# Second attention of a two-block transformer kernel: transposed output from stationary values, probabilities divided on GpSimd

## The edit

The values become the stationary operand and the transposed probabilities of four query heads move. Two key/value heads are multiplied in alternation, one into PSUM partitions 0 to 63 and one into 64 to 127, so the output is transposed already, and the transposes of the attention's output in `prep("wo")` fall away. A column of the output is then one token, so the sums cannot be divided out of it by partition; instead GpSimd multiplies the probabilities by the reciprocals of the sums before they are transposed. The rows of `w_o` are put in the new order on the host side of the slabs. The last group's transposes and the last value matmuls are put between the output projection's first steps.

```diff
+            # GpSimd
+            for k, (_, t, j) in enumerate(QK_PAIRS):
+                p = ar(QK_P, 2, 4, T)[:, k % 2]
+                pool.wait_ge(q_sums, k + 1)
+                nc.gpsimd.tensor_tensor(p, p, rr[:, t, 4 * j:4 * j + 4].unsqueeze(2).to_broadcast([P, 4, T]), ALU.mult).then_inc(p_norm, 1)
...
+            # VectorE
+            def turn_q(k):
+                _, t, j = QK_PAIRS[k]
+                dve.wait_ge(exp_done, Q_QK + k + 1)
+                nc.vector.reciprocal(rr[:, t, 4 * j:4 * j + 4], rs[:, t, 4 * j:4 * j + 4]).then_inc(q_sums, 1)
+            def copy_q(k):
+                dve.wait_ge(pT_ready, Q_QK + k + 1)
+                if k >= 2:
+                    dve.wait_ge(tr_done, 4 * PREPS.index("wo") + k // 2)
+                nc.vector.tensor_copy(gqa_pT(k), pall[:, 4:6, :].rearrange("p b s -> p (b s)")).then_inc(q_copied, 1)
+            for k in range(len(QK_PAIRS)):
+                most_q(k)
+                if k == 0:
+                    after_first()
+                else:
+                    turn_q(k - 1)
+                if k >= 2:
+                    copy_q(k - 2)
+                if k == 6:
+                    prep("wo", ts=(0,))
+            turn_q(7)
+            copy_q(6)
+            copy_q(7)
...
+            # TensorE
+            def probs_q(k):
+                pe.wait_ge(p_norm, k + 1)
+                if k:
+                    pe.wait_ge(q_copied, k)
+                p = ar(QK_P, 2, 4, T)[:, k % 2]
+                for u in range(4):
+                    for b in range(TT):
+                        c = u * T + b * P
+                        ins = nc.tensor.transpose(ps[4 + c // CH][:, c % CH:c % CH + P], p[:, u, b * P:(b + 1) * P], ident)
+                ins.then_inc(pT_ready, 1)
+            def values_q(k, v):
+                _, t, j = QK_PAIRS[k]
+                pe.wait_ge(q_copied, k + 2)
+                if t:
+                    pe.wait_ge(bank_free, st["wo"].f0 + 1 + j // 2)
+                for b in range(TT):
+                    for a in range(2):
+                        pT = gqa_pT(k + a).rearrange("p (u b s) -> p u b s", b=TT, s=P)[:, :, b, :]
+                        o = ps[6 + j // 2][64 * a:64 * a + 64, :].rearrange("p (u s) -> p u s", s=P)
+                        vc = 1280 + (j + a) * 64
+                        ins = nc.tensor.matmul(o, v[:, b, vc:vc + 64], pT, start=(b == 0), stop=(b == TT - 1))
+                ins.then_inc(tr_done, 1)
...
-            attention(QK_PAIRS, Q_QK, nat, started=1, first_values=lambda: pe.wait_ge(fill_done, 8), before_last=lambda: prep(xn, xn_ready, xn_at("qk_heads"), ts=(0,), pairs="wo"))
-            project_out(st["wo"], xn, xn_ready, xn_at("qk_heads"), lambda: mem_prep(1), first=False)
+            scores_q(1)
+            scores_q(2)
+            probs_q(0)
+            scores_q(3)
+            probs_q(1)
+            scores_q(4)
+            pe.wait_ge(fill_done, 8)
+            values_q(0, nat)
+            probs_q(2)
+            scores_q(5)
+            probs_q(3)
+            scores_q(6)
+            values_q(2, nat)
+            probs_q(4)
+            scores_q(7)
+            probs_q(5)
+            values_q(4, nat)
+            probs_q(6)
+            def last_pairs(at):
+                if at == (0, 0, 1):
+                    probs_q(7)
+                if at == (0, 1, 0):
+                    values_q(6, nat)
+                if at == (1, 0, 1):
+                    pe.wait_ge(bank_free, st["wo"].f0 + 4)
+                    mem_prep(1)
+            project_out(st["wo"], None, None, None, last_pairs, first=False)
```

More of the change, by code:

```diff
@@ L134 @@
 PREPS = ["hy_in", "hy_out", "ffn0", "gla", "gla_out", "ffn1", "qkv", "wo", "xq0", "xo0", "conv0", "xq1", "xo1", "conv1"]
-XNS = ["hy_heads", "gla_heads", "attn", "qk_heads", "xattn0", "x_heads0", "ffn0", "pool", "xattn1", "x_heads1", "ffn1", "final"]
+XNS = ["hy_heads", "gla_heads", "attn", "xattn0", "x_heads0", "ffn0", "pool", "xattn1", "x_heads1", "ffn1", "final"]
 XS = ["mix0", "ffn0", "mix1", "ffn1", "wo", "xo0", "conv0", "pool", "xo1", "conv1"]
@@ L258, in tr_bank @@
         def tr_bank(t, half, base=0, pairs=None):
-            return half if pairs in ("wo", "hy_out") and t == 0 else base + t + 2 * half
+            if pairs == "wo":
+                return 6 + half
+            return half if pairs == "hy_out" and t == 0 else base + t + 2 * half
         def pair(s, n):
@@ L317, in build @@
         pv_done = sem("pv_done")
-        half_out = sem("half_out")
+        q_sums = sem("q_sums")
+        p_norm = sem("p_norm")
+        q_copied = sem("q_copied")
         sq_done = sem("sq_done")
@@ L390, in ring @@
             return 2 if kind in ("x", "gqa") else 3
-        def heads(kind):
-            return 4 if kind == "gqa" else 2
         def score_bank(kind, slot, w):
@@ L411, in out_bank @@
                 return 6
-            if kind == "gqa":
-                return 6 + j // 2
             return 4 + 2 * t + j
@@ L692, in softmax @@
                         act.wait_ge(pT_ready, q - 1)
-                    for u in range(heads(kind)):
+                    for u in range(2):
                         sc = score_bank(kind, (q - q0) % ring(kind), w)
[L695 to L698, removed]
+                        ins = nc.scalar.activation(ar(pa, 2, 2, T)[:, q % 2, u, 0:w], sc[:, u, :], ACT.Exp,
+                                                   bias=nb[:, t, c + u:c + u + 1], accum_out=rs[:, t, c + u:c + u + 1])
                     ins.then_inc(exp_done, 1)
@@ L951, in _, with exps_q @@
             blocks(8, QK_FILLS, 4, (4,))
-            softmax(QK_PAIRS, Q_QK, None, lambda k: fill_out("F", 1) if k == 0 else None)
-            prep("wo", ts=(0,))
+            def exps_q(k):
+                _, t, j = QK_PAIRS[k]
+                q = Q_QK + k
+                act.wait_ge(nb_ready, q + 1)
+                if k >= 2:
+                    act.wait_ge(pT_ready, q - 1)
+                sc = score_bank("gqa", k % 2, T)
+                for u in range(4):
+                    h = 4 * j + u
+                    ins = nc.scalar.activation(ar(QK_P, 2, 4, T)[:, k % 2, u, :], sc[:, u // 2, u % 2, :], ACT.Exp, bias=nb[:, t, h:h + 1],
+                                               scale=qsc[:, t, 0, h:h + 1], accum_out=rs[:, t, h:h + 1])
+                ins.then_inc(exp_done, 1)
+            for k in range(len(QK_PAIRS)):
+                exps_q(k)
+                if k == 0:
+                    fill_out("F", 1)
+                if k == 6:
+                    prep("wo", ts=(0,))
             splits(st["fillF"], 1, 2)
@@ L1228, in post @@
                             dve.wait_ge(pv_done, q - 1)
[L1229 to L1233, removed]
+                        nc.vector.tensor_copy(ar(pbuf(kind)[1], 2, CH)[:, q % 2, 0:2 * w], ps[ring(kind) + q % 2][:, 0:2 * w]).then_inc(pT_copied, 1)
                 for q, (kind, t, j) in enumerate(pairs, q0):
@@ L1239, in softmax @@
                     sc = score_bank(kind, (q - q0) % ring(kind), w)
[L1240 to L1247, removed]
+                    nc.vector.tensor_reduce(nb[:, t, c:c + 2], sc, AX, ALU.max, negate=True).then_inc(nb_ready, 1)
                     if first and q == q0:
@@ L1620, in _, with most_q @@
             splits(st["fillF"], 0, 1)
-            def qk_heads(t, c):
-                dve.wait_ge(pv_done, Q_QK + 4 * t + 2 * c + 2)
-                step(nc.vector.reciprocal(rr[:, t, 8 * c:8 * c + 8], rs[:, t, 8 * c:8 * c + 8]))
-                sync()
-                heads_out(xn[:, t, c * CH:(c + 1) * CH], ps[out_bank("gqa", t, 2 * c)][:, :], 8 * c, 8, 64, t).then_inc(xn_ready if c else half_out, 1)
-            softmax(QK_PAIRS, Q_QK, lambda k: qk_heads(k // 4, k % 4 // 2) if k in (1, 3, 5) else None, after_first)
-            prep("wo", ts=(0,))
+            def most_q(k):
+                _, t, j = QK_PAIRS[k]
+                dve.wait_ge(scores_ready, Q_QK + k + 1)
+                most = mx[:, t, 4 * j:4 * j + 4]
+                step(nc.vector.tensor_reduce(most.rearrange("p (j u) -> p j u", u=2), score_bank("gqa", k % 2, T), AX, ALU.max))
+                sync()
+                nc.vector.tensor_tensor(nb[:, t, 4 * j:4 * j + 4], most, qsc[:, t, 1, 4 * j:4 * j + 4], ALU.mult).then_inc(nb_ready, 1)
+            def turn_q(k):
+                _, t, j = QK_PAIRS[k]
+                dve.wait_ge(exp_done, Q_QK + k + 1)
[5 more added lines that the diff above has]
+                nc.vector.tensor_copy(gqa_pT(k), pall[:, 4:6, :].rearrange("p b s -> p (b s)")).then_inc(q_copied, 1)
+            for k in range(len(QK_PAIRS)):
+                most_q(k)
+                if k == 0:
+                    after_first()
+                else:
+                    turn_q(k - 1)
+                if k >= 2:
+                    copy_q(k - 2)
+                if k == 6:
+                    prep("wo", ts=(0,))
+            turn_q(7)
+            copy_q(6)
+            copy_q(7)
             splits(st["fillF"], 1, 2)
```

(54 more changed lines are left out.)

## What the kernel has to compute

```python
def attend_block(q_blk):
    scores = jnp.einsum('bkgqd,bksd->bkgqs', q_blk, kt).astype(jnp.float32)
    p = jax.nn.softmax(scores, axis=-1).astype(vt.dtype)
    return jnp.einsum('bkgqs,bksd->bkgqd', p, vt)

o = lax.map(attend_block, qb)
o = o.transpose(1, 0, 4, 2, 3, 5).reshape(b, s, N_HEADS * HEAD_DIM)
return o @ w_o
```

## Baseline

| what | us |
|---|---|
| time, median of 3 | 1323.62 |
| the profiled execution's own time | 1324.57 |
| span of the profiled execution | 1322.8 |
| TensorE busy (PE) | 1299.8 (98%) |
| VectorE busy (DVE) | 915.3 (69%) |
| ScalarE busy (ACT) | 683.4 (52%) |
| GpSimd busy (POOL) | 97.5 (7%) |
| TensorE in the chain that ended last | 90% of the span |

### Its profile

One profiled execution on the slowest core, in us unless ns is written; L12 is line 12 of the kernel. 1 busy time (PEld: TensorE's weight loads), 2 busy tenths in 40 slices (PEclk: granted clock), 3 DMA queues, 4 the chain that ended last, 5 costly groups with the idle time before them and its releaser, 6 DMA issues.

```text
span 1322.8 us, 17783 instructions
## 1 busy us (share of the span) xinstructions
PE 1299.8 (98%) x7105; PEld 1117.1 (84%) x7105; DVE 915.3 (69%) x989; ACT 683.4 (52%) x817; POOL 97.5 (7%) x139
## 2 busy tenths in 40 slices
PE   9999999999999999999999999999999999999997
PEld 6878888888888888888888888888888888888885
DVE  5987755558567865556887664787777554677776
ACT  5664444445754444444655544566666543466663
POOL 3101000001330100000220100000001100000000
PEclk9999999999999999999999999999999999999999
DMA  9723655556443655554650633555557342355540
GB/s 344 298 96 126 204 192 190 190 191 228 162 158 104 246 192 191 190 191 174 251 179 3 223 128 142 193 191 191 190 191 253 145 160 107 148 191 191 190 161 32
DMA packets 36065, 235.56 MB, mean 178 GB/s; under 512 B 4136, under 2 KB 4512, under 8 KB 10016
## 3 DMA queue, kind: packets, MB, share of 16 engines
q1 hardware_dynamic: 30384, 217.07, 46.0%
q0 software_dynamic: 4608, 15.82, 3.6%
q10 hardware_dynamic: 1008, 1.77, 0.4%
HBM read 232.54 MB, written 2.10 MB: 177 GB/s over the span
## 4 chain that ended last, share of the span: by engine, by line
PE 90%; DVE 6%; ACT 2%; issue 1%; POOL 0%; DMA 0%; DVEq 0%; POOLq 0%; ACTq 0%
PE ps L1901 22%; PE ps L1895 12%; PE ps L1916 7%; PE ps L1917 7%; PE ps L1918 7%; PE ps L1778 4%; PE ps L1780 4%; PE ps L1779 4%; PE ps L1808 3%; PE ps L1810 3%; PE ps L1809 3%; PE ps L2152 2%; PE ps L1748 2%; DVE wl L1052 1%; PE ps L1837 1%
## 5 line engine op out<-in xcount | busy, mean ns | idle before, releaser
L1052 DVE TENSOR_TENSOR wl<-raw,wh 128x2048 fp32r<-128x2048 f32 x203 | 463.2, 2290 | 146.6 <-ACT wh L593 146.1
L593 ACT ACTIVATE wh<-raw 128x2048 fp32r<-128x2048 f32 x203 | 386.8, 1908 | 133.4 <-PE ps L1901 77.0
L1901 PE MATMUL ps<-xhl,wh 128*128 128x512 f32 x1376 | 328.2, 391 | 0.0
L1901 PEld LDWEIGHTS ps<-xhl,wh 128*128 128x128 f32 x1376 | 252.9, 188 | 48.9
L1895 PEld LDWEIGHTS ps<-xhl,wl 128*128 128x128 f32 x1376 | 176.0, 191 | 10.4 <-DVE wl L1052 3.1
L1895 PE MATMUL ps<-xhl,wl 128*128 128x256 f32 x1376 | 180.9, 284 | 2.4 <-DVE wl L1052 2.0
L1916 PE MATMUL ps<-wh,hh 128*128 128x512 f32 x432 | 168.4, 390 | 3.0 <-DVE hl L1345 3.0
L1917 PE MATMUL ps<-wl,hh 128*128 128x512 f32 x432 | 168.1, 389 | 0.0
L1918 PE MATMUL ps<-wh,hl 128*128 128x512 f32 x432 | 168.1, 389 | 0.0
L1916 PEld LDWEIGHTS ps<-wh,hh 128*128 128x128 f32 x432 | 81.1, 188 | 21.1 <-DVE hl L1345 3.7
L1918 PEld LDWEIGHTS ps<-wh,hl 128*128 128x128 f32 x432 | 81.1, 188 | 16.8
(11 more groups left out here) (269 smaller groups left out, 1754.8 us busy)
## 6 DMA issues: line engine op xcount, KB each, us to landing
raw<-in_w_slabs SPq DMA_DIRECT2D x203, 1024.0 KB, 4.8
raw<-in_w_slabs SPq DMA_DIRECT2D x4, 512.0 KB, 8.1
X<-in_x SPq DMA_DIRECT2D x2, 512.0 KB, 5.7
qk<-in_mem POOLq DMA_DIRECT2D x1, 1024.0 KB, 13.9
gains<-in_mem_norm POOLq DMA_DIRECT2D x2, 512.0 KB, 10.6
gains<-in_ln_mix_g POOLq DMA_DIRECT2D x2, 512.0 KB, 12.2
gains<-in_ln_mix_b POOLq DMA_DIRECT2D x2, 512.0 KB, 6.0
gains<-in_ln_ffn_g POOLq DMA_DIRECT2D x2, 512.0 KB, 4.3
```

Source lines behind the costliest of these rows:

```text
L593: nc.scalar.activation(wh[:, s % RING, :], raw[:, s % LOWS, :], ACT.Copy).then_inc(wh_ready, 1)
L1052: nc.vector.tensor_tensor(wl[:, s % LOWS, :], raw[:, s % LOWS, :], wh[:, s % RING, :].bitcast(F32), ALU.subtract)\
L1901: ins = nc.tensor.matmul(ps[bank + a], wa[:, kt, a * P:(a + 1) * P], xhl[:, kt, :, :], start=False, stop=(kt == KT - 1), skip_group_check= ...
```

## Expected

TensorE set the time before; the circle through GpSimd was to pace pairs at 3.45 us plus some 0.2 us. Projection start 4.0 us earlier, plus 0.8, minus 2.5, gains 2.3 us: 1321.3 us, range 1315.5 to 1327.5.

## Timing with the edit

The kernel needs nearly the same time, 0.16% more.

The changed kernel takes 1326.26 us (median of 16 runs, 1324.47 to 1327.42) against 1323.62 us before (16 runs, 1323.15 to 1325.06). The ratio of the runs is 1.0016, 95% interval 1.001 to 1.0023: about 2.1 us slower (the medians differ by 2.6 us). The profiled execution took 1326.58 us.

What follows compares the result with a forecast made beforehand.

Steps and rivals of the forecast that it cites:

- TensorE's work: Scores to output projection: 14.6 us of values and 1.9 us of transposes go, 7.0 us of f32 matmuls come in.
- GpSimd's multiply: Before each pair's transposes: GpSimd's 128x1024 multiply takes about 2.9 us, 23 us for eight pairs.
- The circle through GpSimd: Exponentials, reciprocal and handoffs, GpSimd, transposes, handoffs, with two probability buffers: 6.9 us for two pairs, 3.45 us each.
- TensorE's wait for the first divided probabilities: Before the first transposes of probabilities: TensorE waits some 4 us for GpSimd's first normed probabilities.
- The step that failed: In the circle of pairs: VectorE's order adds some 0.2 us to the 3.45 us of each pair.
- the output projection would start: End of the attention pairs: the projection starts near 718.4 us instead of 722.4 us, 4.0 us sooner.
- The other part of the sum: Inside the output projection: the last pair's transposes and values add 2.5 us, transposes saved there give back 0.8 us.
- The rival named for a slower kernel: GpSimd multiply 3.5 us, handoffs half a microsecond more per circle: pair 4.0 us, kernel 1326.5 us; slower overall given 0.24.

## Looking back

### Why the prediction was wrong

The forecast was 1321.3 us, a gain of 2.3 us; the change cost about 2.1 us. The main cause is two pauses that the new order of work makes in TensorE, 2.60 and 4.31 us, and the half clock that followed them, 3.6 us. The larger pause is a matter of program order: on VectorE the split of the first 128 tokens' attention output was put ahead of a copy that TensorE was waiting for, and it waited there for ScalarE's half, which came behind a group of exponentials. TensorE stood still for 4.31 us. With the split moved on both engines and nothing else changed, the pause was 1.37 us and the kernel took 1321.75 us, 0.9981 of the time before (0.9971 to 0.999), against 1.0016 (1.001 to 1.0023) for the change as it was. Below, the stretch is the time from the scores of the second group to the first matmul behind the output projection, 56.45 us before and 59.40 us after.

Point by point:

- TensorE's work: the forecast took 14.6 us of value matmuls and 1.9 us of transposes out and put 7.0 us in, a gain of 9.5 us. That was nearly right in sum: the four groups of new value matmuls take 1.87 us each at full clock, 7.5 us. It was right by luck. A group has four f32 matmuls in the program and eight rows in the trace, so the sixteen are 32 rows, and at the forecast's 0.44 us for a row of 512 columns they would cost an estimated 14 us one after the other. The two halves of the array's columns do overlap: rows of the two begin within 0.04 us of each other, and four such pairs take 1.87 us. The two errors cancelled. The Trainium skill, "TensorEngine Tiling (Array Packing)", section Tiling Modes, says that different tiles can run their matmuls in parallel; the trace agrees.
- GpSimd's multiply was put at 2.9 us, from a mean of 1.54 us for a 128x512 operation; it took 1.89 us. That mean hid a median of 1.04 us, from which 128x1024 is an estimated 2.1 us. The size was off, but the kernel's time hung little on it, as the next point shows. The Trainium skill, "GPSIMD Engine Reference", section Elementwise — side-by-side cycle accounting, measured 4497 ns for a 2048-element f32 add; half of that, an estimate of 2.25 us, would have been nearer than mine.
- The circle through GpSimd (exponentials, multiply, transposes, and with two buffers back to the exponentials) was to set 3.45 us for a pair of query block and key head, the groups of the result. The pace was 3.40 us, but for another reason: without the division two pairs took 6.80 us, and with it 6.81. What fills them is TensorE's own work, some 6.2 us, and two short waits, 0.34 and 0.26 us, for VectorE's copies of the transposes. So the nearness of 3.45 to 3.40 is luck too.
- TensorE's wait for the first divided probabilities was put at 4 us and was 2.6 us. With the division left out, 1.84 us came back as a wait for the exponentials, and at equal clock the first value matmuls came only 0.8 us sooner.
- The step that failed is the one that put VectorE's order at "some 0.2 us" a pair. The forecast counted VectorE's work in a pair, and did not follow what stands ahead of what at the seventh pair. There TensorE stood still for 4.31 us, and for 1.37 us with the split moved: the order cost 2.9 us, and the slow matmuls behind the pause 1.4 us more. By the forecast the output projection would start 27.9 us into the stretch, 4 us sooner than the 31.9 us before; it started at 32.7 us. The other part of the sum held better: the last pair's work inside the projection was to cost 2.5 - 0.8 = 1.7 us and cost 2.1 us (24.5 us of projection became 26.7).
- A second term was missing: the forecast left the clock out altogether. It priced the first 4 us of waiting as 4 us. After the pauses the granted clock fell from 1.00 to 0.50, the lower of its two levels, and eight transposes took 1.97 us instead of 1.09. With idle matmuls (products of zeros that nobody reads) put into both pauses the clock stayed at 1.00 and the waits stayed where they were; the stretch became 3.63 us shorter and the kernel took 1323.1 us, 0.9992 of the time before. The Trainium skill, "TensorE: Matmul & The Clock Gate", section The HAM clock gate, says that the array runs at half rate by default and that activity releases it, and that the same kernel can meet the gate at another phase in each run. The trace agrees with the first: the clock was 0.50 behind the first pause and 1.00 where idle matmuls filled it. For the second the runs show that pauses of the same length ended both ways in programs that are the same up to there: 2.60 us was followed by a clock of 0.50 in the changed kernel, and 2.59 us by 1.00 in the one with the split moved.
- The rival named for a slower kernel, a GpSimd multiply of 3.5 us and a pair of 4.0 us, was not what happened: they were 1.89 and 3.40 us. Its 1326.5 us is near the measured 1326.26 us by chance.

The sum for the stretch: 9.0 us of work gone (14.6 + 1.9 - 7.5); 6.9 us of pauses and 3.6 us of slow clock come in, 1.5 us more than the gain. The stretch grew by 2.95 us; the other 1.4 us were not taken apart. With the split moved and idle matmuls in what is left of the pauses the kernel took 1320.14 us, 0.9972 of before, so some 3.7 us of gain were there. No larger gain came without GpSimd: with the split moved and the division left out it was 1321.24 us, 0.9979 of before. Of the other 5.3 us some 4 us are the waits themselves, 2.6 and 1.4 us, which idle matmuls fill but don't shorten.

### What to carry to other kernels

An engine that is full can hide the order of work on the engines beside it; when a change takes work from it, their program order can become its waiting time, as here. So when TensorE is given less to do, walk through the in-order queues of the engines that feed it, at the places where something new is inserted, and ask what each instruction there waits for, not only how long it takes. Price a pause of TensorE as the pause and, where the profile shows the clock falling behind it, the slow matmuls too; idle matmuls in pauses that stayed gave 3.6 us of the attention and its projection back here. Make them end before the wait does: with eight of them in the shortened late pause the next matmul began 0.34 us after its operand was ready, and without them 0.06 us.

### What the runs showed of the hardware that was not expected

Pauses of TensorE as short as 1.84 and 2.60 us were followed by a granted clock of 0.62 and 0.50 over the next 4 us of the profile. But pauses of the same lengths in other profiles, 1.84 and 2.59 us, left it at 1.00, though the programs were the same up to there; one of 1.37 us left it at 1.00 too. So the same pause can cost the clock in one execution and not in another. With the split moved, and the first pause left, ten executions spread over 1319.9 to 1323.3 us, and the fastest three are those with the highest mean clock. Behind the first pause of the changed kernel, where work began again at 694.24 us, the clock was 0.50 up to 698 us, 0.70 on average up to 702 us, and 1.00 from there.

GpSimd multiplied 128x1024 f32 by a value broadcast over each 256 columns in 1.89 us, 1.85 ns an element of a partition. Its 128x512 subtractions elsewhere in the changed kernel took 1.04 and 1.08 us at the median, 2.0 to 2.1 ns an element; their means of 1.40 and 1.54 us come from a few of about 3.1 us, the cause of which was not looked for.
